# K and V projected with stationary weights as three products of rounded halves, and two reorderings around them

### Which function is being tuned?

```python
def _mixer_proj(hn, w_in):
    proj = hn @ w_in            # (tokens, 1024) @ (1024, D_IN)
    ...
    u, q, k, v, qi, ki, wi, gs, ga = parts
    ...
def _layer(x, attn_fn, s0_re, s0_im, p):
    h = x + 0.5 * _swiglu(_rms_norm(x, p['g_ffn1']), p['w_ffn1_in'], p['w_ffn1_out'])
    hn = _rms_norm(h, p['g_mix'])
    u, q, k, v, qi, ki, wi, gs, ga = _mixer_proj(hn, p['w_in'])
    s5_y, s_re, s_im = _s5_branch(u, s0_re, s0_im, p)      # a complex scan over the tokens
    att = attn_fn(q, k, v, qi, ki, wi) @ p['w_att_proj']   # indexer scores, top-k, sparse attention
    mixed = jax.nn.sigmoid(gs) * s5_y + jax.nn.sigmoid(ga) * att
    h = h + mixed @ p['w_out']
    h = h + 0.5 * _swiglu(_rms_norm(h, p['g_ffn2']), p['w_ffn2_in'], p['w_ffn2_out'])
    return h, k, v, ki, s_re, s_im
```

### What was edited?

K and V become eight tiles of 128 columns that go through `linear_tile`, with the order of the last two products exchanged. ScalarE copies each tile out with the features on the partitions (K into `kT`, V into two buffers), TensorE turns it by token (`turn_rows`), and ScalarE copies the turned rows out. VectorE makes the low halves of the eight weight tiles between the steps of the scan, and GpSimd makes the low half of the activations before instead of after K and V. The two orders changed: the load of the last query tile stands ahead of the four loads of the samples' u, and the 16 top-k rounds of the first block of scores are spread over the additions of the indexer scores, ahead of the scan. SyncE issues 28 pages (12 between the loads of the weights) instead of 20, and ScalarE 16 instead of 24.

```diff
         ga_lows = (ga_low[:, 0, :, :], ga_low[:, 1, :, :], ga_low2[:, :, :])
+        values_t = idxm[:, 0:2 * NT].rearrange("p (b n) -> p b n", b=2)
         v_rows = vtok.rearrange("p a n -> p (a n)")
...
-            "index_keys_turned", "index_keys_out", "keys_turned", "keys_out", "logits_ready", "relu_done",
+            "index_keys_turned", "index_keys_out", "rows_turned", "rows_out", "logits_ready", "relu_done",
             "index_added", "prompt_selected",
...
-        LAYERS = [("idx", 1, 1), ("u", 4, 1), ("q", 4, 1), ("kv", 4, 1), ("gs", 8, 1), ("glu", 8, 2)]
+        LAYERS = [("idx", 1, 1), ("u", 4, 1), ("q", 4, 1), ("kv", 8, 1), ("gs", 8, 1), ("glu", 8, 2)]
         first_tile, slot_base, n_, sl_ = {}, {}, 0, [0, 0]
...
-        UQ = 8
+        UQ, KV = 16, 8
         SPLIT = UQ + 16
...
-        ACT_PAGES, POOL_PAGES = 6, 20
-        SP_PAGES = NB * NPAGE - 4 * ACT_PAGES - POOL_PAGES
+        ACT_PAGES, POOL_PAGES, SP_EARLY = 2, 20, 12
+        SP_PAGES = NB * NPAGE - KV * ACT_PAGES - POOL_PAGES
...
                 sp.dma_start(uch[16 * k:16 * k + 16, :, 0:NC], scr_u[k].rearrange("q (g c) n -> c (q g) n", c=GC)).then_inc(s["u_in"], 16)
+            load_tile("q", 3, C_Q)
             for k in range(NS):
                 sp.dma_start(uch[64 + 16 * k:80 + 16 * k, :, NC:UC], scr_us[k].rearrange("q (g c) n -> c (q g) n", c=GC)).then_inc(s["u_in"], 16)
-            load_tile("q", 3, C_Q)
-            load("kv", (0, rows("w_in"), C_K, 256))
+            for i in range(KV):
+                load_tile("kv", i, C_K)
+                if i == 2:
+                    sp.wait_ge(s["chunk_inputs"], 4)
+                    sp.wait_ge(s["par_in"], 16 * PARAMS)
+                if i >= 2:
+                    for k in range(2):
+                        kidx_page(sp, 2 * (i - 2) + k)
...
-            sp.wait_ge(s["chunk_inputs"], 4)
-            sp.wait_ge(s["par_in"], 16 * PARAMS)
-            with sp.Fori(0, SP_PAGES // 4) as i:
+            with sp.Fori(SP_EARLY // 4, SP_PAGES // 4) as i:
                 for k in range(4):
...
             load("gs", (0, rows("w_in"), C_GS, P), hi=1)
-            sp.wait_ge(s["evac"], EV0 + first_tile["gs"])
+            sp.wait_ge(s["rows_out"], KV)
             for a, n in ((ktok, "k"), (vtok, "v")):
...
                     pe.wait_ge(s["rhs_high"], HN_SPLIT)
-                for p, (w, x) in enumerate(((slot_high[slot], h_high), (slot_low[slot], h_high), (slot_high[slot], u_low))):
-                    if p == 1:
+                low_first = tl < UQ - KV
+                terms = [(slot_high[slot], h_high), (slot_low[slot], h_high), (slot_high[slot], u_low if low_first else hn_low)]
+                for p, (w, x) in enumerate(terms if low_first else (terms[0], terms[2], terms[1])):
+                    if w is slot_low[slot]:
                         pe.wait_ge(s["low_by_dve"], tl + 1)
...
                         pe.wait_ge(s["rhs_low"], U_SPLIT)
+                    if p == 1 and tl == UQ - KV:
+                        pe.wait_ge(s["rhs_low"], U_SPLIT + HN_SPLIT)
                     for k in range(DK):
...
                 ins.then_inc(s["mm_done"], 1)
-            for tl in range(UQ):
+            for tl in range(UQ - KV):
                 linear_tile(tl)
...
-            def turn_keys(j):
-
-                if j:
-                    pe.wait_ge(s["keys_out"], j)
-                for tt in range(5):
-                    m = P if tt < 4 else 32
-                    dst = ps[:, 3, P * tt:P * tt + P] if tt < 4 else ps[:, 7, 0:32]
-                    ins = pe.transpose(dst, ktok[0:m, tt, P * j:P * j + P], ident[0:m, 0:m])
-                ins.then_inc(s["keys_turned"], 1)
-
-            def kv_body(i, slot, n, ready):
-                pe.wait_ge(w_ready[slot], ready)
-                pe.wait_ge(s["evac"], n + (EV0 - 1))
-                if i == 2:
-                    pe.wait_ge(s["evac"], n + EV0)
-                w = wslot[:, slot, 0:2048].rearrange("p (k n) -> p k n", k=DK)
+            def turn_rows(i):
+
+                b = 4 * ((first_tile["kv"] + i) % 2) + 2
+                src = kT[:, i, :] if i < 4 else values_t[:, i % 2, :]
+                pe.wait_ge(s["evac"], EV0 + first_tile["kv"] + i + 1)
+                if i >= 2:
+                    pe.wait_ge(s["rows_out"], i - 1)
                 for tt in range(4):
-                    acc(ps[:, 4 * slot + tt // 2, 256 * (tt % 2):256 * (tt % 2) + 256],
-                        [(hn[:, k, tok_out(tt)], w[:, k, :]) for k in range(DK)])
-                    if i >= 2 and tt % 2:
-                        turn_keys(2 * i - 4 + tt // 2)
-                sample_cols(4 * slot + 2, lambda k, c: w[:, k, 64 * c:64 * c + 64]).then_inc(s["mm_done"], 1)
-            for i in range(4):
-                n = first_tile["kv"] + i
-                kv_body(i, n % 2, n, slot_base["kv"][n % 2] + 16 * (i // 2 + 1))
-            pe.wait_ge(s["evac"], EV0 + first_tile["gs"])
+                    pe.transpose(ps[:, b, P * tt:P * tt + P], src[:, P * tt:P * tt + P], ident[:])
+                pe.transpose(ps[0:32, b + 1, 0:P], src[:, SEQ:NT], ident[:]).then_inc(s["rows_turned"], 1)
+
+            for i in range(KV):
+                linear_tile(UQ - KV + i)
+                if i:
+                    turn_rows(i - 1)
+            turn_rows(KV - 1)
...
             pe.wait_ge(s["toep_in"], 16 * 4 * CH)
-            pe.wait_ge(s["keys_out"], 4)
+            pe.wait_ge(s["rows_out"], KV)
             pe.wait_ge(s["scan_done"], 1)
...
                 n = first_tile["u"] + tl
-                slot, (layer, i) = n % 2, ("uq"[tl // 4], tl % 4)
+                slot, (layer, i) = n % 2, (("u", "q")[tl // 4], tl % 4) if tl < UQ - KV else ("kv", tl - (UQ - KV))
                 act_e.wait_ge(w_ready[slot], slot_base[layer][slot] + 16 * (i // 2 + 1))
...
             weights_high(1)
-            for tl in range(UQ):
+            for tl in range(UQ - KV):
                 if tl < 4:
...
                     relus(1 + (tl - 1) // 2, (tl - 1) % 2)
-                if tl + 2 < UQ:
+                if tl + 1 < UQ - KV:
                     weights_high(tl + 2)
...
             act_e.wait_ge(s["par_in"], 16 * PARAMS)
-            for i in range(4):
+            act_e.wait_ge(s["index_added"], 24)
+
+            def rows_out(i):
+                b, c0 = 4 * ((first_tile["kv"] + i) % 2) + 2, P * (i % 4)
+                dst = (ktok, vtok)[i // 4]
+                act_e.wait_ge(s["rows_turned"], i + 1)
+                act_e.activation(dst[:, 0:4, c0:c0 + P], ps[:, b, :].rearrange("p (t n) -> p t n", t=4), ACT.Copy)
+                act_e.activation(dst[0:32, 4, c0:c0 + P], ps[0:32, b + 1, 0:P], ACT.Copy).then_inc(s["rows_out"], 1)
+
+            weights_high(UQ - KV + 1)
+            for i in range(KV):
                 n = first_tile["kv"] + i
-                half, c0 = n % 2, 256 * (i % 2)
-                dst = (ktok, vtok)[i // 2]
                 for k in range(ACT_PAGES):
-                    kidx_page(act_e, NB * NPAGE - ACT_PAGES * (4 - i) + k)
-                for j in range(2 * i - 4, 2 * i - 2) if i >= 2 else ():
-                    act_e.wait_ge(s["keys_turned"], j + 1)
-                    act_e.activation(kT[:, j, 0:SEQ], ps[:, 3, :], ACT.Copy)
-                    act_e.activation(kT[:, j, SEQ:NT], ps[:, 7, 0:32], ACT.Copy).then_inc(s["keys_out"], 1)
+                    kidx_page(act_e, NB * NPAGE - ACT_PAGES * (KV - i) + k)
                 act_e.wait_ge(s["mm_done"], MM0 + n + 1)
-                act_e.activation(dst[:, 0:4, c0:c0 + 256].rearrange("p (a b) n -> p a b n", a=2),
-                                 ps[:, 4 * half:4 * half + 2, :].rearrange("p a (b n) -> p a b n", b=2), ACT.Copy)
-                for c in range(4):
-                    ins = act_e.activation(dst[0:32, 4, c0 + 64 * c:c0 + 64 * c + 64], ps[32 * c:32 * c + 32, 4 * half + 2, 0:64], ACT.Copy)
-                ins.then_inc(s["evac"], 1)
+                if i >= 4 + 2:
+                    act_e.wait_ge(s["rows_turned"], i - 1)
+                dst = kT[:, i, :] if i < 4 else values_t[:, i % 2, :]
+                act_e.activation(two(dst), pair(n % 2, 0), ACT.Copy).then_inc(s["evac"], 1)
+                if i:
+                    rows_out(i - 1)
+                if i + 2 < KV:
+                    weights_high(UQ - KV + i + 2)
+            rows_out(KV - 1)
             def outputs(q4):
...
+            pool.wait_ge(s["mm_done"], MM0 + first_tile["u"])
+            pool.wait_ge(s["rhs_low"], U_SPLIT)
+            for i in range(HN_SPLIT):
+                rhs_low(hn_low[:, 2 * i:2 * i + 2, :], hn[:, 2 * i:2 * i + 2, :], h_high[:, 2 * i:2 * i + 2, :])
             pool.wait_ge(s["chunk_inputs"], 4)
...
                     kidx_page(pool, i * 4 + (SP_PAGES + k), "kidx_pool_in")
-            pool.wait_ge(s["mm_done"], MM0 + first_tile["gs"])
-            for i in range(HN_SPLIT):
-                pool.wait_ge(s["rhs_high"], i + 1)
```

(35 more changed lines are left out.)

### What did one profiled run look like?

How to read it: one execution, slowest core, us unless ns; L and a number is a source line. 1 busy time by engine, 2 the same in 40 slices (tenths; PEclk the granted TensorE clock), 3 DMA queues, 4 the chain that set the end, 5 groups by cost and what they waited for, 6 DMA issues and landing times.

```text
span 1402.2 us, 28629 instructions
## 1 busy us (share of the span) xinstructions
PE 1329.1 (95%) x11286; PEld 1254.1 (89%) x11286; DVE 826.7 (59%) x1392; ACT 550.5 (39%) x810; POOL 379.5 (27%) x501
## 2 busy tenths in 40 slices
PE   6999999999999999997999889899989999999996
PEld 5999999999996978875999876679989999999996
DVE  4355555566555246985987432326788648755864
ACT  5433122212235241134877532323655324522444
POOL 4124344467963302022667513110000000000000
PEclk9999999999999999998999999999999999999998
DMA  9768778877233482235221569582455426533431
GB/s 132 207 193 256 250 234 273 248 242 246 77 108 93 88 136 77 51 107 87 76 61 53 185 230 348 194 294 79 127 153 164 139 76 199 178 108 121 128 91 64
DMA packets 244673, 216.26 MB, mean 154 GB/s; under 512 B 32001, under 2 KB 203145, under 8 KB 244570
## 3 DMA queue, kind: packets, MB, share of 16 engines
q1 hardware_dynamic: 202272, 138.38, 33.9%
q0 software_dynamic: 21808, 66.12, 15.7%
q10 hardware_dynamic: 20490, 10.36, 3.4%
HBM read 182.22 MB, written 31.41 MB: 152 GB/s over the span
## 4 chain that ended last, share of the span: by engine, by line
PE 88%; DVE 4%; ACT 3%; issue 2%; SPq 1%; DMA 1%; ACTq 0%; DVEq 0%
PE ps L825 32%; PE ps L919 16%; PE ps L969 9%; PE ps L803 6%; PE ps L1284 4%; PE ps L1300 3%; PE ps L1401 3%; PE ps L1109 3%; PE ps L1370 2%; PE ps L1453 1%; DVE uv L2667 1%; PE ps L1432 1%; PE ps L1061 1%; PE ps L1315 1%; PE ps L1324 1%
## 5 line engine op out<-in xcount | busy, mean ns | idle before, releaser
L2169 DVE TENSOR_TENSOR w_low<-wraw,w_high 128x1024 fp32r<-128x1024 f32 (+1 forms) x121 | 149.0, 1233 | 142.6 <-ACT w_high L1517 127.1
L1517 ACT ACTIVATE w_high<-wraw 128x1024 fp32r<-128x1024 f32 x75 | 79.4, 1060 | 242.9 <-PE ps L825 239.2
L825 PE MATMUL ps<-hn_high,w_high 128*128 128x272 f32 x704 | 146.2, 289 | 2.9 <-DVE w_low L2169 2.9
L825 PE MATMUL ps<-hn_high,w_low 128*128 128x272 f32 x704 | 146.2, 289 | 0.0
L825 PE MATMUL ps<-hn_low,w_high 128*128 128x272 f32 x704 | 145.6, 288 | 0.0
L825 PEld LDWEIGHTS ps<-hn_high,w_high 128*128 128x128 f32 x704 | 111.2, 189 | 3.0 <-issue 3.0
L825 PEld LDWEIGHTS ps<-hn_low,w_high 128*128 128x128 f32 x704 | 111.1, 189 | 0.0
L825 PEld LDWEIGHTS ps<-hn_high,w_low 128*128 128x128 f32 x704 | 110.4, 190 | 0.0
L825 PE MATMUL ps<-act_high,w_high 128*128 128x272 f32 x464 | 96.6, 289 | 2.2 <-DVE sg L2169 1.1
L825 PE MATMUL ps<-act_high,w_low 128*128 128x272 f32 x464 | 96.0, 288 | 0.0
L825 PE MATMUL ps<-act_low,w_high 128*128 128x272 f32 x464 | 95.7, 287 | 0.0
(11 more groups left out here) (451 smaller groups left out, 3139.3 us busy)
## 6 DMA issues: line engine op xcount, KB each, us to landing
wraw<-in_w_ffn_in SPq DMA_DIRECT2D x44, 512.0 KB, 5.3
wraw<-in_w_ffn_out SPq DMA_DIRECT2D x32, 512.0 KB, 4.5
sums_even<-in_w_ffn_in POOLq DMA_DIRECT2D x44, 256.0 KB, 4.3
scr_w<-sums_even POOLq DMA_DIRECT2D x44, 256.0 KB, 4.1
wfront<-scr_w SPq DMA_DIRECT2D x44, 256.0 KB, 3.5
wraw<-scr_w SPq DMA_DIRECT2D x44, 256.0 KB, 3.6
wfront<-in_w_ffn_in SPq DMA_DIRECT2D x33, 256.0 KB, 3.2
wraw<-in_w_ffn_in SPq DMA_DIRECT2D x33, 256.0 KB, 3.3
```

Source lines behind the costliest of these rows:

```text
L825: ins = pe.matmul(ps[:, bank + h, 0:HALF], a[:, k, :], x[:, lo_at(k) if x is x_lo else k, h * HALF:(h + 1) * HALF], start=(k == 0 and a is ...
L1517: act_e.activation(wh[:, j % 2, :, :], wraw[:, j, :, :], ACT.Copy).then_inc(s["hi_done"], 1)
L2169: return dve.tensor_tensor(o, a, b, op)
```

### What were the times without the change?

| | before |
|---|---|
| median of 3 runs | 1403.02 us (1402.98 to 1405.59) |
| span of the profiled execution | 1402.2 us |
| TensorE busy | 1329.1 us (95%) |
| VectorE busy | 826.7 us (59%) |
| ScalarE busy | 550.5 us (39%) |
| GpSimd busy | 379.5 us (27%) |
| share of the chain that ended last: PE, DVE, ACT | 88%, 4%, 3% |

### Faster or slower?

Run time went down by 1.0%.

| | before | after |
|---|---|---|
| median | 1403.0 us (1401.55 to 1405.59, 4 runs) | 1392.22 us (1387.87 to 1394.91, 4 runs) |
| ratio after / before, 95% interval | | 0.9898 [0.9869, 0.9928] |
| span of the profiled execution | 1402.2 us | 1389.4 us |
| PE, DVE, ACT busy | 1329.1, 826.7, 550.5 us | 1319.4, 839.1, 559.4 us |
| share of the chain: PE, DVE, ACT | 88%, 4%, 3% | 84%, 9%, 3% |

The ratio and its interval are as recorded; the plain quotient of the two medians is 0.9923, which lies inside the interval. The gain is 0.8 to 1%.

A forecast was written before the change was run, and what follows sets the result against it. The prediction took the stretch from the first K/V matmul to the scan's first output to be all TensorE on the chain. Its terms, 10 + 3 - 1.5, gave 11.5 us saved and 1391.5 us, range 1386.5 to 1397.5.

The forecast's parts named there:

- K and V: First K/V matmul to first output of the scan, on TensorE: 67.0 us would become 57, 10 us less.
- The scan with eight low halves between its steps: VectorE's scan of 44.5 us plus 9.9 us of low halves: done 54 us after its start, just ahead of TensorE.
- VectorE 1.5 us late at the head weights: At the samples' head weights, VectorE, 2.3 us early before, would come about 1.5 us late, given back from the gain.
- The load of the last query tile: Weights issued ahead of the sample loads but queued behind the prompt's loads: 3 us gained of 5.8.
- The 5.8 us of issue time: Sample loads issued ahead of the last query tile's weights: 5.8 us, of which the forecast counted 3 us.
- The attention behind would only shift: Attention, behind the changed stretch: it should only shift, with no term of its own in the sum.
- The way to a slower kernel: Low halves or ScalarE's page issues late at each of eight tiles, 2 us each: 1407.5 us; slower given 0.04.

### Why was the prediction right?

The measured 1392.22 us lies 0.7 us from the 1391.5 predicted. The main cause of the gain is that TensorE needs 54.7 instead of 67.05 us from the first K/V matmul to the outputs of the scan, and that VectorE had been cleared of 16 top-k rounds so that the shorter stretch could reach the end. Both are needed. With the rounds put back behind the scan, the faster K and V took 0.9996 of the time before [0.9968, 1.0023], TensorE waiting 18.64 us for VectorE. The two reorderings without the new K and V took 0.9985 [0.9951, 1.002]. Together they take 0.9898 [0.9869, 0.9928]. That the time was met so closely is partly luck: the terms missed by 1 to 2.5 us in both directions, and one of them did not follow from its own numbers.

Step by step:

- **K and V: 57 us predicted, 10 saved; 54.7 measured, 12.35 saved.** The way was right, and the step was too small. A turn was priced at 0.65 us and took 0.47 between two tiles (547.49 to 547.96), which is 1.1 us for the six that lie there. A tile was priced at 6.2 us and took 6.09 (547.96 to 554.05), 0.9 us for eight. The last two turns with their waits took 2.5 us where 3.3 were counted, and 0.4 us of waiting for a low half came on top. The prediction also called the stretch before all TensorE's work, but 3.9 us of it were waits for ScalarE's copies, of which one of 0.88 us and one of 0.17 are left.
- **Why K and V got shorter.** With the same layout but one float32 product, which leaves out the two products with low halves, the stretch took 64.6 us. So 9.9 of the 12.35 us come from three products of rounded halves in place of a float32 one, and 2.4 from the layout and its shorter waits. A tile took 7.41 us in float32 (7.88 with its turn) and 6.09 as three products, 0.82 of it. The Trainium skill, "FP8 and Floating Point Precision", section "TensorE Precision Notes", says that a true FP32 product takes four passes through the array; an estimate from that page, three passes against four, is 0.75. The trace agrees in direction, and gives 0.82.
- **What the arithmetic was worth at the end.** Less than 9.9 us: with the float32 product the kernel took 0.9929 of the time before [0.9904, 0.9954], 5.3 us more than the changed kernel with the load of the last query tile put back, on the same chip, and the spans of the two traces are 6.4 us apart. TensorE, later by 9.9 us, no longer waited 2.57 us for VectorE. Most of the timed gain stayed without the faster arithmetic, more than the 2.4 us of the layout explain; that part is open.
- **The scan with eight low halves between its steps: done 54 us after its start predicted; 54.6 measured** (535.41 to 590.01), level with the outputs of the scan on TensorE at 590.07. The number is partly luck. One of the eight low halves was made ahead of the scan (at 533.64). The other seven took 1.14 us each from start to the next start, 8.0 us in all. The remaining 2.2 us are the scan's own steps, which took 2.70 instead of 2.53 us at first and 2.48 instead of 2.32 later. Why they were slower is not shown.
- **VectorE 1.5 us late at the head weights predicted; it was 4.1 us late, and TensorE waited 2.57 us.** The 1.5 does not follow from the prediction's own numbers. Early by 2.3, less 10 for the low halves, plus 15 for the rounds, less 13 for TensorE is 5.7 us late, and 2.7 if the scan's start 3 us earlier is counted. In the traces VectorE was early by 2.34 us, began the scan 3.1 us earlier, lost 10.2, gained 16.0, and TensorE came 15.4 us earlier: 4.1 us late. TensorE had 2.1 us of matmuls of its own between the head weights and the page turns, so only 2.57 us of it became a wait. With four top-k rounds just ahead of the head weights left out, that wait disappeared and VectorE waited 2.03 us for TensorE. With 2.7 in place of 1.5 the sum would have been 1392.7 us, with 5.7 it would have been 1395.7, both inside the stated range.
- **The load of the last query tile: 3 us predicted.** The chunk inputs did start 3.05 us earlier, but the load's place explains at most half of that: its weights landed 1.5 us earlier, and with the load put back 1.4 us later again. The other half is that the tile itself took 6.26 us from start to end instead of the 7.80 of the kernel before, whose clock was low there (0.67 from 524 to 528 us, its first product 3.56 us instead of 2.27). With the load put back that product took 2.27 us too, after as long a wait (3.26 us, 3.31 before), so this half is scatter of the clock. A kernel with the same instructions up to there (four rounds left out later) began K and V at 537.81, 2.45 us later than the changed kernel and 0.6 earlier than the kernel before, so the hit on 3 us is luck. The 5.8 us of issue time that the load went around were not there to be won: issued at 512.91, it took 9.28 us to land, behind the eight loads of the prompt. In the times the load is worth nothing that can be seen: put back, it left 0.9888 [0.9852, 0.9923].
- **The attention behind would only shift.** It started 15.4 us earlier and the end came 12.8 us earlier. In between the lead grew to 18.1 us and fell again in two places where the granted clock was lower after. One is a stretch of 50 us (0.90 after, 1.00 before). In the other 16 small matmuls took 3.45 us instead of 1.87; with four top-k rounds left out far ahead of it they took 3.46, and with K and V as one float32 product 1.87, though all these kernels run the same instructions there. So the loss comes and goes without an edit in that part, and it is not shown to be a cost of the change.
- **The way to a slower kernel, every tile late by 2 us for its low half or for ScalarE, did not come.** One tile waited, 0.43 us.

So the total hit closer than its terms: K and V gave 2.3 us more than the sum had, the load and VectorE gave 2.6 us less, and the clock took from one stretch what it gave in another. The prediction had the right mechanism, with one term that did not add up.

### What carries over to other kernels?

Where one engine's stage is shortened, the engine that works beside it becomes the limit as soon as its slack is used up: read that slack (here 2.3 us at the head weights) before pricing the gain, add up both engines' shifts in full, and clear work from the second engine where it lies idle earlier. Here neither the faster K and V without the moved rounds (0.9996) nor the reorderings without the new K and V (0.9985) could be told from the kernel before; together they gave about 1%. A load moved ahead of others on the same queue is worth at most what its landing moves (1.5 us here), not what its issue moves (6.6 us).

### What did the runs show of the hardware?

- A float32 matmul over 272 columns costs 7.41 / 16 = 0.46 us, and three of rounded halves 6.09 / 16 = 0.38 us in a stretch at full granted clock (1.00 from 535 to 590 us in both traces). So the split saves 18% of TensorE's time, while it asks for a rounding (1.06 us on ScalarE) and a subtraction (1.23 us on VectorE) for each tile.
- The same six matmuls of 512 and 32 columns took 1.97 us at a granted clock of 1.00 (626.9 to 628.8 us of the kernel after) and 3.48 us at 0.50 (638 to 641.4 us of the kernel before). The traces show these two levels, 2.4 and 1.2 GHz, and the shares between them in windows that hold both. The Trainium skill, "TensorE: Matmul & The Clock Gate", section "What's actually happening", says that the gate follows how busy the engine has been and that only these two levels are seen on it; the levels of 1.00 and 0.50 agree. The wait just in front does not settle it: after 2.78 and 2.77 us of waiting the six took 3.48 and 3.66 us, and after 1.40 us 1.97, but after 1.42 us they took 2.72 in the kernel before, and after 1.39 us 3.34 with the rounds put back, where TensorE had stood idle for 18.64 us shortly before. What such a stretch costs, 1.5 us for these six, was not in the sum.
